# Expert loop of a hybrid decoder trunk: gate and up weights in runs of 1024 columns, and the scatter moved behind the next expert's first gate run

## The chip, the cores and the metric

One Trainium2 chip, one core of it. The time is the device time of one execution in microseconds (us). Five engines work side by side and wait for each other through semaphores: TensorE (PE, matrix products into PSUM), VectorE (DVE), ScalarE (ACT), GpSimd (POOL) and SyncE (SP, which here starts nearly all transfers).

## The reference

Two layers on 256 tokens of width 1024. The part that the change touches is the channel mixer of the second layer, a mixture of eight experts, of which each token uses two:

```python
def moe_swiglu(x, router_w, router_b, w_gate_up, w_down):
    t = x.reshape(bsz * s, d)
    logits = (t @ router_w).astype(jnp.float32) + router_b.astype(jnp.float32)
    top_vals, top_idx = lax.top_k(logits, TOP_K)
    top_w = jax.nn.softmax(top_vals, axis=-1)
    gates = jnp.sum(jax.nn.one_hot(top_idx, N_EXPERTS, dtype=jnp.float32) * top_w[..., None], axis=1)
    out = jnp.zeros((bsz * s, d), jnp.float32)
    for e in range(N_EXPERTS):
        out = out + gates[:, e:e + 1] * swiglu(t, w_gate_up[e], w_down[e]).astype(jnp.float32)
    return out.astype(x.dtype).reshape(bsz, s, d)
```

`swiglu` is `(silu(g) * u) @ w_down`, with g and u the two halves of `x @ w_gate_up`. The hidden width of an expert is 3584, so an expert has 1024 x 7168 gate and up weights and 3584 x 1024 down weights, 44.0 MB in float32, and the eight have 352 MB.

## The kernel before

The kernel runs the trunk (two token mixers, two attentions, a dense SwiGLU) in a fixed order without loops, and then a hardware loop over the eight experts (`Fori(0, NE)` on each engine). One pass of the loop works on one expert.

**Tokens.** Router results give each expert at most 128 tokens in a pass. `gather(0)` and `gather(1)` (L1005) multiply the tokens with a 0/1 matrix `pick` and so fetch the next expert's tokens, four feature tiles each; ACT (`xg_high`, L1323) and DVE (`xg_low`, L1872) split them into a high and a low part, `xg_hi` and `xg_lo`. The result of an expert, `ye`, is added to the tokens in `h` by four matmuls with the transposed and weighted `pick` (`gT`), each followed by an addition on DVE. This is the scatter, `add` in the plan (L1091 on PE, L1955 on DVE).

**Weights.** They come in chunks of 128 x 2048 values (1 MB) into seven buffers (`raw_e`: `ring`, `memT`, `v`, `trigT`). Each chunk is worked on as two halves of 1024 columns. For each half ACT writes the high part `w_hi` (L639) and DVE the low part `w_lo` (L642), and PE forms three products with it (`three`, L726 to L728: high by high, low of the weights by high, high of the weights by low). There are six slots for halves, so the splits run at most six halves ahead of PE: the split of half u waits until PE is done with half u-6 (L636). A chunk's buffer is loaded anew by SP once DVE has split its second half (L672). An expert has 84 halves. A half feeds six matmuls of 512 columns.

**Order within a pass** (`make_plan`, L169 to L191): 14 gate/up blocks `gu(b)` of 256 gate and 256 up columns (4 halves each, one PSUM bank), the transposes `eT` of two blocks' results after every second one, `down(0)` behind block 9, after the last block `gather(0)`, the last `eT`, `gT` and `down(1)`, then `gather(1)` and the four `add`. At each block ACT computes silu of the gate half (L1353) and DVE multiplies by the up half into `h1` (L1926). ACT and DVE split up to four halves beyond the end of a block (`AHEAD_H`) before they wait for its result. At the end of a pass they split what is left of the next expert's first six halves, 88 and 89 in the count of the pass, and jump back. At the top of its pass DVE first computes `pickg` (L1913, two instructions) and `pick` of the next expert (L1917, two), and only then splits half 6.

The chunks of gate and up weights are fetched as two transfers of 128 x 4 x 256 values, so in contiguous rows of 1 KB; those of down weights in one transfer with rows of 4 KB (`source`, L567 to L574).

Of the kernel before, what the change touches and what calls it, by code (L numbers as in the profile page):

```python
# [23 lines left out]
ALU = mybir.AluOpType  # L24
# [8 lines left out]
L = 2  # L33
# [29 lines left out]
EBLK = FE // 256  # L63
# [41 lines left out]
def make_plan():  # L105
# [66 lines left out]
    def gu(b):  # L172
        add([("gu", b)], [(("egu", b, c), True, None) for c in range(2) for _ in range(2)])
# [5 lines left out]
    gu(0)  # L179
    for b in range(1, EBLK):  # L180
        gu(b)
        if b % 2 == 0:
            add([("eT", b // 2 - 1)])
        if b == EPIECES[0][1] + 1:
            down(0)
    add([("eT", EBLK // 2 - 1)])
    add([("gT",)])
    down(1)
    for t in range(TT):
        for n in range(2):  # L190
            add([("add", t, n)])  # L191
# [8 lines left out]
EPIECES = ((0, 8), (8, 14))  # L200
TRUNK, EXPERT = make_plan()
PLAN, LOOP = TRUNK.names, EXPERT.names
AT = {name: i for i, name in enumerate(PLAN)}
LAT = {name: len(PLAN) + j for j, name in enumerate(LOOP)}
PER = len(LOOP)
# [37 lines left out]
def trunk_kernel(nc, a, out):  # L243
    with ExitStack() as ctx:
# [84 lines left out]
        h1 = fa.cut(4 * 256).rearrange("p (b n) -> p b n", b=4)  # L329
        xTf = fa.cut(KD * T).rearrange("p (k n) -> p k n", k=KD)  # L330
# [224 lines left out]
        def source(src, e=None):  # L555

            def tiles(w):
                return w.rearrange("(k p) n -> p k n", p=P)

            kind = src[0]  # L560
            if kind == "a":
                _, name, l, n0, c = src
                return 4, [(0, tiles(a[name][l])[:, 4 * c:4 * c + 4, n0:n0 + BLK])]
            if kind == "c":
                _, name, l, n0 = src
                return 8, [(0, tiles(a[name][l])[:, :, n0:n0 + 256])]
            if kind in ("fgu", "egu"):  # L567
                _, b, c = src
                w, f = (a["ffn_w_gate_up"][0], FF) if kind == "fgu" else (a["moe_w_gate_up"][0, e], FE)
                return 4, [(256 * g, tiles(w)[:, 4 * c:4 * c + 4, g * f + 256 * b:g * f + 256 * b + 256])  # L570
                           for g in range(2)]
# [132 lines left out]
        def _(pe):  # L704
# [319 lines left out]
            def expert(it):  # L1024
# [14 lines left out]
                for name in LOOP:  # L1039
                    if name[0] == "gu":  # L1040
                        b = name[1]
                        if b == 0:
                            pe.wait_ge(xg_lo_ready, it * 2 + 2)
                        o = lbegin(name)
                        for c in range(4):
                            w_h, w_l, done = loaded()
                            for k in range(2):
                                kk = 2 * c + k
                                w = slice(k * BLK, (k + 1) * BLK)
                                ins = three(o, xg_hi[:, kk, :], xg_lo[:, kk, :], w_h[:, w], w_l[:, w], kk == 0,  # L1050
                                            kk == KD - 1)
                            ins.then_inc(part_done if done[0] == "part" else mm_done, 1)
                        if b == EBLK - 1:

                            pe.wait_ge(pick_ready, it + 2)
                            pe.wait_ge(ga_read, it * 2 + 2)
                            gather(0)
                    elif name[0] == "eT":
                        i = name[1]
                        o = lbegin(name)  # L1060
                        pe.wait_ge(h1_ready, it * EBLK + (h1_0 + 2 * i + 2))
                        for b in range(2):
                            for f in range(2):
                                ins = pe.transpose(o[:, (2 * b + f) * P:(2 * b + f + 1) * P],  # L1064
                                                   h1[:, (2 * i + b) % 4, f * P:(f + 1) * P], ident[:, :])
                        ins.then_inc(mm_done, 1)
                    elif name[0] == "gT":
                        o = lbegin(name)
                        pe.wait_ge(pickg_ready, it + 1)
                        for t in range(TT):  # L1070
                            ins = pe.transpose(o[:, t * P:(t + 1) * P], pickg[:, t, :], ident[:, :])
                        ins.then_inc(mm_done, 1)
                    elif name[0] == "edn" and name[2] == 0:
                        piece = name[1]
                        lo, hi = EPIECES[piece]
                        os = [lbegin(("edn", piece, n)) for n in range(2)]
                        for f in range(2 * (hi - lo)):
                            if f % 4 == 0:
                                pe.wait_ge(a_lo_ready, it * (EBLK // 2) + (a_0 + (lo // 2 + f // 4 + 1)))
# [11 lines left out]
                    elif name[0] == "add":  # L1091
                        _, t, n = name
                        o = lbegin(name)
                        if t == 0 and n == 0:
                            pe.wait_ge(gT_ready, it + 1)
                            pe.wait_ge(ye_ready, it * 4 + 4)
                        pe.matmul(o, gT[:, t, :], ye[:, n * BLK:(n + 1) * BLK], start=True, stop=True).then_inc(mm_done, 1)
# [3 lines left out]
            with pe.If(most > P):  # L1101
                with pe.Fori(0, NE) as e:
                    expert(e + NE)


        @block.scalar
        def _(act):
# [224 lines left out]
            h1_0, a_0 = 2 * FBLK, FBLK + L * H  # L1332

            def expert(it):
# [12 lines left out]
                for name in LOOP:  # L1347
                    i = LAT[name]
                    if name[0] == "gu":
                        b = name[1]  # L1350
                        act.wait_ge(h1_ready, it * EBLK + (h1_0 + b - 3))
                        o = lresult(name)
                        nc.scalar.activation(sil[:, b % 4, :], o[:, 0:256], ACT.Silu).then_inc(sil_ready, 1)  # L1353
                    elif name[0] == "eT":
# [4 lines left out]
                                             ACT.Copy).then_inc(a_hi_ready, 1)  # L1359
                    elif name[0] == "edn" and name[1] == 0:  # L1360
# [3 lines left out]
                        act.wait_ge(ye_ready, it * 4 + n + 1)  # L1364
                        act.sem_inc(bank_free[i % RING_BANKS], 1)
                    elif name[0] == "gT":
                        ahead(name)
                        act.wait_ge(ga_done, it * 2 + 3)
                        xg_high(0)
                    elif name == ("edn", 1, 1):  # L1370
                        ahead(name)
                        act.wait_ge(ga_done, it * 2 + 4)
                        xg_high(1)
# [13 lines left out]
        def _(dve):  # L1387
# [492 lines left out]

            split.first_experts(2, 5)
# [7 lines left out]
            def expert(it):  # L1889
# [30 lines left out]
                for name in LOOP:  # L1920
                    if name[0] == "gu":
                        b = name[1]
                        ahead(name)
                        dve.wait_ge(sil_ready, it * EBLK + (sil_0 + b + 1))
                        o = bank(LAT[name])
                        V.tensor_tensor(h1[:, b % 4, :], sil[:, b % 4, :], o[:, 256:512], ALU.mult).then_inc(h1_ready, 1)  # L1926
                        dve.wait_ge(h1_ready, it * EBLK + (h1_0 + b + 1))
                        lfree(name)
                    elif name[0] == "eT":
# [3 lines left out]
                        dve.wait_ge(a_hi_ready, it * (EBLK // 2) + (a_0 + j + 1))  # L1933
# [3 lines left out]
                        dve.wait_ge(a_lo_ready, it * (EBLK // 2) + (a_0 + j + 1))  # L1937
                        lfree(name)
                    elif name[0] == "edn" and name[1] == 1:
                        n_ = name[2]  # L1940
                        o = lresult(name)
                        dve.wait_ge(ye_ready, it * 4 + (2 + n_))
                        dst = ye[:, n_ * BLK:(n_ + 1) * BLK]
                        V.tensor_tensor(dst, dst, o, ALU.add).then_inc(ye_ready, 1)
                        dve.wait_ge(ye_ready, it * 4 + (3 + n_))
                        lfree(name)
                        if n_ == 1:
                            xg_low(1, it * 2 + 4)
                    elif name[0] == "gT":
# [4 lines left out]
                        xg_low(0, it * 2 + 3)  # L1954
                    elif name[0] == "add":  # L1955
                        _, t, n_ = name
                        o = lresult(name)
                        dst = h[:, t, n_ * BLK:(n_ + 1) * BLK]
                        llink(V.tensor_tensor(dst, dst, o, ALU.add))  # L1959
                        lfree(name)  # L1960
# [3 lines left out]
                assert k[0] == DVE_STEPS, k[0]  # L1964

# [3 lines left out]
            with dve.If(most > P):  # L1969
                with dve.Fori(0, NE) as e:  # L1970
                    expert(e + NE)
            for _ in range(2 * TT):
# [170 lines left out]
```

## Time and profile before

| | |
|---|---|
| median of 3 runs | 2049.83 us (2049.78 to 2052.05) |
| time of the profiled execution | 2049.28 us |
| its span, first to last instruction | 2047.5 us |
| PE busy | 1835.6 us, 90% |
| DVE busy | 1618.5 us, 79% |
| ACT busy | 1114.2 us, 54% |
| one pass of the expert loop | 133.3 us: PE restarts inside the second pass at 1112.33 us and inside the eighth at 1911.99 us |

The eight passes fill the span from 971.72 us to about 2037 us. Each share of busy time is an average over stages with different limits, so the question is which engine stands where, and what ends its wait. A busy matmul row lasts longer (0.39 us) than the distance from one to the next (0.227 us), since they are pipelined; the work of PE is counted by distances of starts. "issue" is idle time for which the profile names no releaser.

### The profile page before, as it was taken

To read this page: it belongs to the slowest core of one execution; us is meant where nothing else is said; L and a number is where in the kernel's file an instruction comes from. 1 tells how busy PE (TensorE), PEld (TensorE's weight loads), DVE (VectorE), ACT (ScalarE), POOL (GpSimd) and SP (SyncE) were. 2 spreads that over 40 slices of the span, in tenths; PEclk is the share of its full clock that TensorE was granted. 3 is DMA by queue.
4 is the path that set the end of the run, shared out by engine and by line. 5 is a ranking of instruction groups with operands and counts; after the bars stand their busy time and mean duration, and the time that the engine had idled before them with its cause. 6 is when DMAs were issued, how large, how long until landed. Compare 5 with 4: busy or idle time off the path is not lost.

```text
span 2047.5 us, 27558 instructions
## 1 busy us (share of the span) xinstructions
PE 1835.6 (90%) x8555; PEld 1493.0 (73%) x8555; DVE 1618.5 (79%) x2018; ACT 1114.2 (54%) x1334; POOL 373.7 (18%) x650
## 2 busy tenths in 40 slices
PE   6667789899988887888998999999999999899996
PEld 6446578788875565787887887878878778788785
DVE  6999875555567998655887987879888888798787
ACT  4212244444442223342776776867767777587675
POOL 4754400299103453011000000000000000000000
PEclk9888899999998888997999999999999999999998
DMA  7133343355543234435998998989989999899894
GB/s 217 65 104 101 124 149 131 118 190 186 188 143 121 83 100 136 155 104 185 318 371 269 365 349 284 374 277 367 350 282 367 336 309 373 267 367 351 285 373 158
DMA packets 355202, 480.70 MB, mean 235 GB/s; under 512 B 11628, under 2 KB 295684, under 8 KB 355092
## 3 DMA queue, kind: packets, MB, share of 16 engines
q1 hardware_dynamic: 353536, 476.10, 68.9%
q0 software_dynamic: 736, 2.13, 0.4%
q10 hardware_dynamic: 820, 1.26, 0.2%
q8 instruction: 38, 0.62, 0.1%
q14 instruction: 72, 0.59, 0.1%
HBM read 478.40 MB, written 1.05 MB: 234 GB/s over the span
## 4 chain that ended last, share of the span: by engine, by line
PE 55%; DVE 27%; issue 11%; ACT 2%; POOL 2%; DMA 1%; DVEq 1%; ACTq 0%; POOLq 0%; SPq 0%
PE ps L726 16%; PE ps L727 15%; PE ps L728 15%; DVE w_lo L642 9%; DVE arena L498 3%; DVE w_lo L621 3%; PE ps L729 1%; PE ps L730 1%; PE ps L731 1%; DVE arena L1629 1%; DVE h L1959 1%; DVE arena L1610 1%; PE ps L1064 1%; DVE a_lo L1934 1%; PE ps L795 1%
## 5 line engine op out<-in xcount | busy, mean ns | idle before, releaser
L726 PE MATMUL ps<-w_hi,x_hi 128*128 128x512 f32 x1264 | 519.1, 411 | 116.2 <-DVE w_lo L621 81.6
L727 PE MATMUL ps<-w_lo,x_hi 128*128 128x512 f32 x1264 | 507.1, 401 | 0.0
L728 PE MATMUL ps<-w_hi,x_lo 128*128 128x512 f32 x1264 | 506.1, 400 | 0.0
L726 PEld LDWEIGHTS ps<-w_hi,x_hi 128*128 128x128 f32 x1264 | 247.5, 196 | 175.0 <-issue 91.5
L642 DVE TENSOR_TENSOR w_lo<-ring,w_hi 128x1024 fp32r<-128x1024 f32 x294 | 346.9, 1228 | 35.5 <-ACT w_hi L639 28.7
L621 DVE TENSOR_TENSOR w_lo<-ring,w_hi 128x2048 fp32r<-128x2048 f32 x97 | 238.9, 2473 | 118.7 <-ACT w_hi L618 116.3
L618 ACT ACTIVATE w_hi<-ring 128x2048 fp32r<-128x2048 f32 x97 | 185.6, 1915 | 221.9 <-PE ps L728 150.8
L639 ACT ACTIVATE w_hi<-ring 128x1024 fp32r<-128x1024 f32 x288 | 288.6, 1052 | 21.5 <-PE ps L728 19.0
L728 PEld LDWEIGHTS ps<-w_hi,x_lo 128*128 128x128 f32 x1264 | 246.5, 195 | 54.1
L727 PEld LDWEIGHTS ps<-w_lo,x_hi 128*128 128x128 f32 x1264 | 247.4, 196 | 51.7 <-issue 1.7
L726 PE MATMUL ps<-w_hi,a_hi 128*128 128x512 f32 x696 | 273.9, 394 | 3.3 <-DVE w_lo L621 3.3
L727 PE MATMUL ps<-w_lo,a_hi 128*128 128x512 f32 x696 | 271.5, 390 | 0.0
L728 PE MATMUL ps<-w_hi,a_lo 128*128 128x512 f32 x696 | 271.4, 390 | 0.0
L2043 POOL TENSOR_TENSOR rstd<-ssq 128x1 f32<-128x1 f32 x14 | 4.1, 291 | 1405.7 <-ACT hn L1151 1401.5
L642 DVE TENSOR_TENSOR w_lo<-trigT,w_hi 128x1024 fp32r<-128x1024 f32 x192 | 226.5, 1221 | 10.6 <-ACT w_hi L639 5.1
L639 ACT ACTIVATE w_hi<-trigT 128x1024 fp32r<-128x1024 f32 x192 | 194.0, 1053 | 14.2 <-PE ps L728 14.2
L726 PEld LDWEIGHTS ps<-w_hi,a_hi 128*128 128x128 f32 x696 | 131.2, 188 | 32.3 <-issue 5.7
L728 PEld LDWEIGHTS ps<-w_hi,a_lo 128*128 128x128 f32 x696 | 131.1, 188 | 27.6
L727 PEld LDWEIGHTS ps<-w_lo,a_hi 128*128 128x128 f32 x696 | 131.2, 188 | 26.7
L498 DVE SCALAR_TENSOR_TENSOR arena<-arena,taps 128x256 f32<-128x256 f32 x180 | 133.0, 781 | 3.3 <-DVE arena L1610 3.3
L1353 ACT ACTIVATE arena<-ps 128x256 f32<-128x256 f32 x112 | 43.0, 384 | 163.0 <-PE ps L728 162.9
L642 DVE TENSOR_TENSOR w_lo<-memT,w_hi 128x1024 fp32r<-128x1024 f32 x96 | 113.2, 1220 | 7.3 <-ACT w_hi L639 5.0
(271 smaller groups left out, 2498.6 us busy)
## 6 DMA issues: line engine op xcount, KB each, us to landing
ring<-in_moe_w_gate_up SPq DMA_DIRECT2D x214, 512.0 KB
trigT<-in_moe_w_gate_up SPq DMA_DIRECT2D x112, 512.0 KB
trigT<-in_moe_w_down SPq DMA_DIRECT2D x40, 1024.0 KB
ring<-in_moe_w_down SPq DMA_DIRECT2D x40, 1024.0 KB
memT<-in_moe_w_gate_up SPq DMA_DIRECT2D x64, 512.0 KB
v<-in_moe_w_gate_up SPq DMA_DIRECT2D x64, 512.0 KB
ring<-in_w_in SPq DMA_DIRECT2D x28, 1024.0 KB
ring<-in_ffn_w_gate_up SPq DMA_DIRECT2D x44, 512.0 KB
```

The source lines that it names most:

```text
L498: return E.scalar_tensor_tensor(conv[:, c, :], src, w, conv[:, c, :], ALU.mult, ALU.add)
L618: self.eng.activation(w_hi[:, m % SPLITS, :], ring[:, n % RAW, :], ACT.Copy).then_inc(hi_done, 1)
L621: self.eng.tensor_tensor(w_lo[:, m % SPLITS, :], ring[:, n % RAW, :], w_hi[:, m % SPLITS, :].bitcast(F32), ALU.subtract).then_inc(low_done ...
L639: self.eng.activation(hi, src, ACT.Copy).then_inc(hi_done, 1)
L642: self.eng.tensor_tensor(lo, src, hi.bitcast(F32), ALU.subtract).then_inc(low_done[self.who], 1)
L726: pe.matmul(o, hi, w_h, start=start, stop=False)
L727: pe.matmul(o, hi, w_l, start=False, stop=False)
L728: return pe.matmul(o, lo, w_h, start=False, stop=stop)
L729: pe.matmul(o, w_h, hi, start=start, stop=False)
L730: pe.matmul(o, w_h, lo, start=False, stop=False)
L731: return pe.matmul(o, w_l, hi, start=False, stop=stop)
L1353: nc.scalar.activation(sil[:, b % 4, :], o[:, 0:256], ACT.Silu).then_inc(sil_ready, 1)
```

## The change

The gate and up columns are no longer taken in 14 mixed blocks but in eight runs (`RUNS`): gate columns 0 to 1023, up columns 0 to 1023, and so on, the last pair with 512 columns. A run of 1024 columns has 8 halves and fills two PSUM banks. Each of its chunks is one transfer with rows of 4 KB (2 KB in the last pair). Silu and the multiplication work on 512 columns at a time, 7 of each in a pass in place of 14. The transposes come in pairs behind the next gate run. Both gathers stand behind the last up run. The scatter of an expert is executed in the next pass, behind the first gate run; the first pass scatters a zeroed `ye`, and a scatter behind the loop, in an If/Else block, takes the last expert's.

```diff
-    gu(0)
-    for b in range(1, EBLK):
-        gu(b)
-        if b % 2 == 0:
-            add([("eT", b // 2 - 1)])
-        if b == EPIECES[0][1] + 1:
+    for i in range(EGRP):
+        gu(2 * i)
+        if i == 0:
+            for t in range(TT):
+                for n in range(2):
+                    add([("add", t, n)])
+        if i > 0:
+            add([("eT", 2 * i - 2)])
+            add([("eT", 2 * i - 1)])
+        gu(2 * i + 1)
+        if i == 2:
             down(0)
-    add([("eT", EBLK // 2 - 1)])
     add([("gT",)])
+    add([("eT", EJ - 1)])
     down(1)
-    for t in range(TT):
-        for n in range(2):
-            add([("add", t, n)])
...
+RUNS = [(g, c0, cols) for c0, cols in ((0, 1024), (1024, 1024), (2048, 1024), (3072, 512)) for g in range(2)]
...
+            if kind == "egu":
+                _, r, c = src
+                g, c0, cols = RUNS[r]
+                k = CHUNK // cols
+                return k, [(0, tiles(a["moe_w_gate_up"][0, e])[:, k * c:k * c + k, g * FE + c0:g * FE + c0 + cols])]
...
+                        if r == len(RUNS) - 1:
                             pe.wait_ge(pick_ready, it + 2)
                             pe.wait_ge(ga_read, it * 2 + 2)
-                            gather(0)
+                            for i in range(2):
+                                gather(i)
...
-                        if piece == 1:
-                            gather(1)
...
+            def scatter(it):
+
+                pe.wait_ge(gT_ready, it + 1)
+                pe.wait_ge(ye_ready, it * 4 + 4)
+                for name in SCATTER:
+                    _, t, n = name
+                    i = LAT[name]
+                    pe.wait_ge(bank_free[i % RING_BANKS], it * (PER // RING_BANKS) + i // RING_BANKS)
+                    pe.matmul(bank(i), gT[:, t, :], ye[:, n * BLK:(n + 1) * BLK], start=True,
+                              stop=True).then_inc(mm_done, 1)
...
             with pe.If(most > P):
                 with pe.Fori(0, NE) as e:
                     expert(e + NE)
+                scatter(2 * NE)
+            with pe.Else():
+                scatter(NE)
...
+            link(V.memset(ye, 0.0))
+            V.sem_inc(ye_ready, 4)
+            link(V.memset(gT[:, :, :], 0.0))
+            V.sem_inc(gT_ready, 1)
             split.first_experts(2, 5)
...
                         lfree(name)
+                        if j == EJ - 1:
+                            for k_ in range(2):
+                                xg_low(k_, it * 2 + (3 + k_))
```

The last instructions of a pass on DVE, before. `x_lo` is `xg_low(1)`, `h` is the scatter's addition, the two rows of `w_lo` are halves 88 and 89:

```order
L1944 TENSOR_TENSOR arena<-arena,ps 128x512
L1945 REGISTER_ALU
L1874 REGISTER_ALU
L1875 TENSOR_TENSOR x_lo<-ps,x_hi 128x512
L1905 REGISTER_ALU
L1959 TENSOR_TENSOR h<-h,ps 128x512
...
L642 TENSOR_TENSOR w_lo<-ring,w_hi 128x1024
L641 REGISTER_ALU
L642 TENSOR_TENSOR w_lo<-ring,w_hi 128x1024
L1967 REGISTER_ALU
L1967 COMPARE_AND_BRANCH
```

The same place after the change:

```order
L1972 TENSOR_TENSOR arena<-arena,ps 128x512
L1973 REGISTER_ALU
L654 REGISTER_ALU
L655 TENSOR_TENSOR w_lo<-ring,w_hi 128x1024
L654 REGISTER_ALU
L655 TENSOR_TENSOR w_lo<-ring,w_hi 128x1024
L2006 REGISTER_ALU
L2006 COMPARE_AND_BRANCH
```

One `xg_low` and the four additions have left the end of the pass; the jump follows the two splits in both. On PE the end of a pass, before, with `gather(1)` (L1010) and the scatter (L1097) between the last product of `down(1)` and the jump:

```order
L727 MATMUL ps<-w_lo,a_hi 128x512
L728 MATMUL ps<-w_hi,a_lo 128x512
L1010 MATMUL ps<-arena,hn 128x128 x8
L1096 ISA
L1097 MATMUL ps<-arena 128x512 x4
L1099 REGISTER_ALU
L1099 COMPARE_AND_BRANCH
```

And where the scatter stands on PE after the change, between the last product of the first gate run and the first of the first up run:

```order
L740 MATMUL ps<-w_lo,x_hi 128x512
L741 MATMUL ps<-w_hi,x_lo 128x512
L1111 REGISTER_ALU
L1112 ISA
L1117 MATMUL ps<-arena 128x512 x4
L1042 REGISTER_ALU
L614 REGISTER_ALU
L739 MATMUL ps<-w_hi,x_hi 128x512
```

So PE now goes from the last product of `down(1)` straight to the jump and the next expert's first product. At the top of a pass DVE has the same instructions as before up to the split of half 6, and behind it splits halves 6 to 11 before the scatter's additions. Ahead of its loop DVE has four instructions more (two memsets and two semaphore steps).

## Rows read from the trace of the kernel before

**Rows 1.** Waits in one pass: engine, line, waited for, us, times, longest.

```profile
ACT arena L1353 <- PE ps L728: 21.1, 13, 7.7
ACT w_hi L639 <- PE ps L728: 5.0, 17, 0.4
DVE w_lo L642 <- ACT w_hi L639: 4.8, 11, 2.5
PE ps L726 <- DVE w_lo L642: 4.2, 1, 4.2
```

**Rows 2.** PE at one boundary, in order of time: start, us, what, idle before.

```profile
1493.72 1.95 PE L1010 MATMUL ps<-arena,hn 128*128 128x128 f32 x16
1496.25 3.70 PE L1097 MATMUL ps<-arena 128*128 128x512 f32 x8 [0.58 <-DVE arena L1944]
1499.39 0.80 PE L726 MATMUL ps<-w_hi,x_hi 128*128 128x512 f32 x1
1500.03 0.40 PE L727 MATMUL ps<-w_lo,x_hi 128*128 128x512 f32 x1
...
1507.77 0.39 PE L728 MATMUL ps<-w_hi,x_lo 128*128 128x512 f32 x1
1512.59 0.80 PE L726 MATMUL ps<-w_hi,x_hi 128*128 128x512 f32 x1 [4.44 <-DVE w_lo L642]
```

**Rows 3.** The last eT on PE, then DVE up to the next pass, in order.

```profile
1476.66 0.66 PE L1064 MATMUL ps<-ident,arena 128*128 128x128 f32 x4 [0.24 <-DVE arena L1926]
...
1480.55 2.36 DVE L642 TENSOR_TENSOR w_lo<-memT,w_hi 128x1024 fp32r<-128x1024 f32 x2 [0.22 <-DVE x_lo L1875]
...
1495.51 0.69 DVE L1944 TENSOR_TENSOR arena<-arena,ps 128x512 f32<-128x512 f32 x1 [0.64 <-DVE arena L1944]
...
1496.41 0.69 DVE L1875 TENSOR_TENSOR x_lo<-ps,x_hi 128x512 fp32r<-128x512 f32 x1 [0.22 <-ACT x_hi L1324]
...
1501.05 2.36 DVE L642 TENSOR_TENSOR w_lo<-ring,w_hi 128x1024 fp32r<-128x1024 f32 x2 [0.22 <-DVE h L1959]
...
1505.53 0.35 DVE L1913 TENSOR_SCALAR arena<-arena 128x128 f32<-128x128 f32 x1 [2.13 <-issue]
...
1510.19 0.35 DVE L1917 TENSOR_SCALAR arena<-arena 128x128 f32<-128x128 f32 x1 [3.77 <-issue]
...
1511.31 2.36 DVE L642 TENSOR_TENSOR w_lo<-memT,w_hi 128x1024 fp32r<-128x1024 f32 x2 [0.24 <-DVE arena L1917]
```

**Rows 4.** DVE at another boundary, the last.

```profile
1904.83 0.35 DVE L1913 TENSOR_SCALAR arena<-arena 128x128 f32<-128x128 f32 x1 [1.86 <-issue]
...
1909.60 0.34 DVE L1917 TENSOR_SCALAR arena<-arena 128x128 f32<-128x128 f32 x1 [3.88 <-issue]
```

**Rows 5.** DVE at the top of the first pass, which no jump precedes.

```profile
974.21 0.35 DVE L1917 TENSOR_SCALAR arena<-arena 128x128 f32<-128x128 f32 x1 [0.38 <-DVE arena L1913]
```

**Rows 6.** PE at its first product of the first pass.

```profile
971.72 0.79 PE L726 MATMUL ps<-w_hi,x_hi 128*128 128x512 f32 x1 [2.43 <-DVE x_lo L1875]
```

**Rows 7.** Stretches: us, busy of PE, PEld, DVE, ACT, POOL, granted clock, DMA share, GB/s.

```profile
1511.00:1511.50 0.50, 0.00 (x0) 0.00 (x0) 0.26 (x2) 0.00 (x0) 0.00 (x0) 0.52 0.00 0
1517.50:1518.00 0.50, 0.50 (x3) 0.41 (x2) 0.50 (x2) 0.00 (x0) 0.00 (x0) 0.66 1.10 381
1536.00:1540.00 4.00, 4.00 (x19) 3.28 (x19) 3.68 (x4) 3.72 (x4) 0.00 (x0) 1.00 1.10 348
1552.00:1556.00 4.00, 4.00 (x19) 3.33 (x18) 3.77 (x5) 3.85 (x5) 0.00 (x0) 1.00 1.03 410
```

**Rows 8.** The end of the last pass, in order of time.

```profile
2026.38 1.95 PE L1010 MATMUL ps<-arena,hn 128*128 128x128 f32 x16
...
2032.78 0.69 DVE L1959 TENSOR_TENSOR h<-h,ps 128x512 f32<-128x512 f32 x1 [0.22 <-PE ps L1097]
2033.69 2.36 DVE L642 TENSOR_TENSOR w_lo<-ring,w_hi 128x1024 fp32r<-128x1024 f32 x2 [0.22 <-DVE h L1959]
2036.81 0.63 ACT L1151 ACTIVATE hn<-h 128x512 f32<-128x512 f32 x1 [5.96 <-DVEq L1973]
```

More of the change, by code:

```diff
@@ L170, in make_plan, with gu @@
     add = loop.add
-    def gu(b):
-        add([("gu", b)], [(("egu", b, c), True, None) for c in range(2) for _ in range(2)])
+    def gu(r):
+        _, _, cols = RUNS[r]
+        add([("gu", r, n) for n in range(cols // BLK)],
+            [(("egu", r, c), True, None) for c in range(KD * cols // CHUNK) for _ in range(2)])
     def down(k):
@@ L204 @@
 LAT = {name: len(PLAN) + j for j, name in enumerate(LOOP)}
+SCATTER = [name for name in LOOP if name[0] == "add"]
 PER = len(LOOP)
@@ L1060, in expert @@
                         o = lbegin(name)
[L1061 to L1065, printed above, removed]
+                        pe.wait_ge(h1_ready, it * EJ + (h1_0 + i + 1))
+                        for f in range(4):
+                            ins = pe.transpose(o[:, f * P:(f + 1) * P], h1e[:, i % 2, f * P:(f + 1) * P], ident[:, :])
                         ins.then_inc(mm_done, 1)
@@ L1088, in expert @@
                                 ins.then_inc(part_done, 1)
-                        if piece == 1:
-                            gather(1)
[L1091 to L1097, printed above, removed]
+                    elif name == SCATTER[0]:
+                        scatter(it)
+            def scatter(it):
[7 more added lines that the diff above has]
+                              stop=True).then_inc(mm_done, 1)
             with pe.Fori(0, NE) as e:
@@ L1359, in expert @@
                                              ACT.Copy).then_inc(a_hi_ready, 1)
+                        if j == EJ - 1:
+                            for k in range(2):
+                                act.wait_ge(ga_done, it * 2 + (3 + k))
+                                xg_high(k)
                     elif name[0] == "edn" and name[1] == 0:
@@ L1920, in expert @@
                 for name in LOOP:
[L1921 to L1927, printed above, removed]
+                    if name[0] == "gu" and RUNS[name[1]][0] == 1:
+                        j = name[1] - 1 + name[2]
+                        o = lresult(name)
+                        dve.wait_ge(sil_ready, it * EJ + (sil_0 + j + 1))
+                        V.tensor_tensor(h1e[:, j % 2, :], sil_e[:, j % 2, :], o, ALU.mult).then_inc(h1_ready, 1)
+                        dve.wait_ge(h1_ready, it * EJ + (h1_0 + j + 1))
                         lfree(name)
@@ L1953, in expert @@
                         lfree(name)
-                        xg_low(0, it * 2 + 3)
                     elif name[0] == "add":
[L1956 to L1960, printed above, removed]
+                        lresult(name)
+                        scatter(it, name, LAT[name], llink)
                 while nxt[0] < EH + HSLOTS:
@@ L1964, in expert, with scatter, last_scatter, done @@
                 assert k[0] == DVE_STEPS, k[0]
+            def scatter(it, name, i, done):
+                _, t, n_ = name
+                dve.wait_ge(mm_done, it * PER + i + 1)
+                dst = h[:, t, n_ * BLK:(n_ + 1) * BLK]
+                done(V.tensor_tensor(dst, dst, bank(LAT[name]), ALU.add))
+                V.sem_inc(bank_free[LAT[name] % RING_BANKS], 1)
+            def last_scatter(it):
+                for k, name in enumerate(SCATTER):
+                    def done(ins):
+                        ins.then_inc(dve_step, 1)
+                        dve.wait_ge(dve_step, it * DVE_STEPS + (base + k + 1))
+                    scatter(it, name, len(PLAN) + k, done)
             DVE_STEPS = 2 * TT + 1 + 2 * TT
@@ L1971, in _ @@
                     expert(e + NE)
+                last_scatter(2 * NE)
+            with dve.Else():
+                last_scatter(NE)
             for _ in range(2 * TT):
```

74 lines of the change are left out of this document (37 added, 37 removed).

## The prediction

> **What bounds the kernel now.** I read three views, in this order. The waits of one pass of the expert loop [rows 1] show an engine that nearly never waits: PE stands once for 4.2 us, for a low part from DVE. ACT waits 21.1 us for PE before its silu and 5.0 us for a free slot, so it is ahead. No row names a transfer. Second, the order of time at a boundary [rows 2]: outside of it PE issues a product every 0.228 us (34 distances between 1500.03 and 1507.77). The pass is therefore bound by PE except in one place, and there by DVE. That place is the start of an expert: PE ends the 36 products of the six halves split in advance and then stands 4.44 us for half 6. Third, DVE in the same stretch [rows 3]. It has split half 89 by 1503.41, jumps back, stands 2.13 us before `pickg` and 3.77 us before `pick`, and starts half 6 at 1511.31, 7.90 us after 1503.41. At the last boundary the stands are 1.86 and 3.88 us [rows 4], nearly the same sum; in the first pass, without a jump, the second is 0.38 us [rows 5]. So both belong to the jump. After PE's stand the granted clock is at the low level, 1.2 GHz: it falls at 1511.0, during the stand, and is back at 1517.7 [rows 7], 5.1 us after PE has restarted. Products are then 0.43 us apart instead of 0.228, which costs some 2.5 us per pass.
>
> The page Runtime: NRT & Kernel Launch of the Trainium skill (Instruction fetch mechanics) says that a taken branch out of the loaded window makes an engine fetch instructions first, in blocks of 256, and that PE holds four times as many as the others. The trace agrees for DVE [rows 3, 5] and shows no such stand on PE [rows 2]. By that rule PE's bare jump after the change would cost nothing.
>
> **Longer rows.** The stretch loading 1 KB rows moves 348 GB/s at a DMA share of 1.10, the one loading 4 KB rows 410 GB/s at 1.03 [rows 7]. So the change will raise the rate of gate and up loads by up to 18%. I price this at nothing. An expert has 29.4 MB of gate and up and 14.7 MB of down weights: 84.4 + 35.8 = 120.2 us at these rates, against 133.3 us per pass. Seven buffers cover the stretches in which PE asks for more, and ACT's waits name PE only. The cover ends if a pass falls below 120 us, which this change does not do.
>
> **Wider evacuations.** Seven silu and seven multiplications of 512 columns in place of 14 of 256 save ACT and DVE a few us per pass, beside PE's work. After a run DVE has four halves ready, 24 products or 5.5 us of PE. It then does two multiplications, in the pairs with transposes also two `a_lo`, at 0.69 + 0.22 us each (the size of the `h` rows) [rows 8], 3.6 us, and one split of 1.2 us: 4.8 us, and PE has the transposes too. So no new wait. If DVE came late, this would be the first place to break. The last `eT` no longer waits for `h1`: 0.24 us saved [rows 3].
>
> **The moved scatter.** I follow one boundary from the end of the last product of `down(1)`, T = 1493.72, to PE's restart with half 6. Before, it is 18.87 us: gather 1.95, wait 0.58, scatter 3.14 (1496.25 to 1499.39), 36 products with a slow first one 8.8, stand 4.44 [rows 2]. All these terms but the restart are cover, since DVE sets the restart. After:
> - DVE ends its second addition to `ye` at T + 2.48 before (1495.51 + 0.69) [rows 3]. Both `xg_low` now stand ahead of the twelve splits of `down(1)`, and the `gT` copy no longer does. One more is 0.69 + 0.22, the copy saves about as much less 0.2, and `gT`'s transposes now precede `eT`, so `down(1)` starts some 0.2 nearer to it: T + 2.9.
> - wait 0.21, splits of 88 and 89 2.36, then 7.90 as before to the split of half 6, and 1.28 until PE restarts.
> - Four more instructions stand ahead of DVE's loop. The second stand begins right behind `pickg`; if instructions come in pieces of fixed place, it now begins inside `pickg`, and its second instruction (0.54) comes behind the stand. I take it, since the steady sum in [rows 3, 4] speaks for pieces; without it the term is 0.
> - Sum: 2.9 + 0.2 + 2.36 + 7.90 + 0.54 + 1.28 = 15.2 us. PE's 36 products need 8.2 of it, so PE stands 7.0 us in place of 4.44 + 0.58.
> - Gather (1.95) and scatter (3.14, and 0.41 for the slow product behind it, 0.64 apart in place of 0.228) are PE's work as before, but now where PE has no wait to fill. They add 5.5: 20.7 us against 18.87.
>
> So each turn is 1.8 us longer, less the 0.24 above and some 0.2 for paired transposes: +1.3 us, seven times, +9.2. The idea that the scatter hides behind products fails, since PE does scatter and products alike. What the move takes away is work that filled PE's wait for DVE. DVE gets 4.6 us shorter at the boundary, PE's cover 5.7 us.
>
> What is queued behind the moved step is harmless. PE's first up run waits until the scatter is done, and its halves 8 to 11 (5.5 us) are split before DVE turns to the additions (3.6 us). ACT needs two silu to free the banks, within the scatter's 3.1 us. SP gets fewer transfers to start and waits for the same splits.
>
> **First and last pass.** The first pass scatters zeros: 3.14 + 0.41, on the path, since PE is not starved there. Its memsets fall into idle time. The eighth pass saves 0.4 without paying a boundary. At the end, before, 2026.38 to 2036.81 is 10.4 us from the last product to the norm [rows 8]. After: 3.1 to the start of the splits, 3.1 for leaving the loop (2033.69 to 2036.81), four additions at 0.91: 9.8. A second stand of 3.8 is possible, and the If has one jump more; I take +1 between -0.6 and +3.
>
> **Sum**: 9.2 + 3.55 - 0.4 + 1 = +13.3 us on the profiled execution's 2049.28 us. The median of the three runs is 0.55 above it: 2063.
>
> **Rivals.**
> (a) Not slower: PE itself stands at its jump. Gather and scatter covered it until now (5.7 us), so the trace bounds it only by that. If it is over some 2.5 us, the clock falls there (it is low after a stand of 2.43 in the first pass too) [rows 6], the 36 products run partly slow inside time that PE would wait anyway, and the later stand is too short to lower the clock again. That gives back up to 2.5 us in each of seven turns, -17: 2045.5. Against it: no break in PE's products behind the jump at 1499.39. 10%.
> (b) DVE arrives better than reckoned: its splits in `down(1)` end on time, and the 0.54 does not come. Some 1.3 us less per turn: 2054. 14%.
> (c) DVE's second stand falls behind half 6 or 7, where splits in advance hide it: 7 x (3.6 + 0.5) less, 2034. It needs another cut of the pieces than four instructions suggest. 5%.
> (d) The change does what it says and transfers were the hidden limit. Then the 84.4 us of gate and up loads set those stretches, where PE's own work is 336 products, 76.6 us, and some transposes: up to 5 us per pass, 2063 - 40 = 2023. No wait in [rows 1] bears it out. 2%.
> (e) DVE stands a third time, 3.6 us more per turn: 2088. 4%.
>
> **Chances and range.** The forecast has 65%. Its own range: the low clock after a stand of 7 us may last 1 us more or less than 5.1 (-6 to +5 in seven turns), the 0.54 (-4), the 0.4 on DVE (-3), the end (-1.6 to +2): 2053 to 2072. With (a) and (b) it reaches down to 2045; (c), (d), (e) stay out, and so do tails. A measurement of this kernel tells 0.2%, 4.1 us, from no change. Slower by more: the forecast, (e) and 0.09 of (b), 0.78. Same: 0.05 of (b) and half of (a), 0.10. Faster: half of (a), (c), (d), 0.12.
>
> **What would show it.** In the waits of a pass PE's stand for `w_lo` grows from 4.2 to about 7 us. DVE's two stands keep a sum of about 5.9 and the second moves ahead of the second `pickg`. There is no idle time on PE at the scatter, and the distance of restarts is 134.6 us in place of 133.3. Gate and up loads run at 400 GB/s or more, with idle stretches of DMA in place of faster passes. It would be wrong if PE breaks off right behind its jump, if the stand at half 6 is under 5 us, or if DVE is late behind an up run.

## The result and the profile after

The changed kernel takes **2068.91 us** (median of 4 runs, 2067.87 to 2072.33), the kernel before 2050.94 us in the same comparison (median of 4). The ratio is 1.0088, 95% interval 1.0071 to 1.0106: slower by 0.9%, some 18 us. The forecast was 2063 us, the range 2045 to 2072. The profiled execution took 2067.87 us, 18.6 more than that of before, and its span is 2066.2 us.

The waits of one pass (1390 to 1523 us; engine, line, waited for, us, times, longest), to be read against [rows 1]:

```profile
ACT w_hi L652 <- PE ps L741: 15.3, 48, 1.6
ACT L1377 <- PE ps L741: 11.5, 1, 11.5
...
PE ps L739 <- DVE w_lo L655: 8.1, 1, 8.1
DVE arena L1939 <- issue: 7.6, 1, 7.6
```

PE still stands once, for the same low part, but 8.1 us in place of 4.2. ACT waits for PE (its silu, L1377, and free slots), and nobody waits for a transfer. A new row names DVE at `pickg` (L1939), idle for 7.6 us with no releaser.

The boundary on PE in order of time, answering to [rows 2]:

```profile
1505.35 0.39 PE L739 MATMUL ps<-w_hi,x_hi 128*128 128x512 f32 x1
...
1513.29 0.39 PE L741 MATMUL ps<-w_hi,x_lo 128*128 128x512 f32 x1
1521.76 0.80 PE L739 MATMUL ps<-w_hi,x_hi 128*128 128x512 f32 x1 [8.08 <-DVE w_lo L655]
```

T, as in the prediction the end of the last product of `down(1)`, is 1505.35 here. The 36 products run on at 0.227 us with no break behind PE's jump, and then PE stands 8.08 us; in the seven turns 8.02 to 8.46, against 4.19 to 4.46 before. T to restart is 16.5 us on average, and was 18.8.

DVE over the same boundary, answering to [rows 3]:

```profile
1506.30 0.68 DVE L1972 TENSOR_TENSOR arena<-arena,ps 128x512 f32<-128x512 f32 x1
1507.27 0.69 DVE L1972 TENSOR_TENSOR arena<-arena,ps 128x512 f32<-128x512 f32 x1 [0.29 <-DVE arena L1972]
1508.18 2.36 DVE L655 TENSOR_TENSOR w_lo<-ring,w_hi 128x1024 fp32r<-128x1024 f32 x2 [0.23 <-DVE arena L1972]
1518.19 0.35 DVE L1939 TENSOR_SCALAR arena<-arena 128x128 f32<-128x128 f32 x1 [7.65 <-issue]
1518.73 0.35 DVE L1939 TENSOR_SCALAR arena<-arena 128x128 f32<-128x128 f32 x1 [0.19 <-DVE arena L1939]
1519.36 0.34 DVE L1943 TENSOR_SCALAR arena<-arena 128x128 f32<-128x128 f32 x1 [0.29 <-DVE arena L1939]
...
1520.48 2.36 DVE L655 TENSOR_TENSOR w_lo<-memT,w_hi 128x1024 fp32r<-128x1024 f32 x2 [0.24 <-DVE arena L1943]
```

The two stands of before, 2.13 ahead of `pickg` and 3.77 ahead of `pick`, are one of 7.65 ahead of the first `pickg` (7.58 to 8.02 in the seven turns). From the end of half 89 to half 6 it is 9.94 us (1510.54 to 1520.48); before it was 7.90.

What the DMA engines do beside it, in stretches (columns as in [rows 7]), first before, then after:

```profile
1501.00:1503.00 2.00, 2.00 (x10) 1.64 (x9) 1.95 (x2) 1.54 (x2) 0.00 (x0) 1.00 0.82 257
1503.00:1505.00 2.00, 2.00 (x10) 1.68 (x9) 0.41 (x1) 1.98 (x3) 0.00 (x0) 1.00 0.14 25
1505.00:1507.00 2.00, 2.00 (x10) 1.65 (x10) 0.69 (x2) 1.99 (x3) 0.00 (x0) 1.00 0.98 342
```

```profile
1509.00:1511.00 2.00, 2.00 (x10) 1.67 (x9) 1.54 (x2) 2.00 (x3) 0.00 (x0) 1.00 1.02 412
1511.00:1513.00 2.00, 2.00 (x10) 1.67 (x9) 0.00 (x0) 1.83 (x3) 0.00 (x0) 1.00 1.01 393
1513.00:1515.00 2.00, 0.68 (x3) 0.21 (x2) 0.00 (x0) 1.47 (x2) 0.00 (x0) 1.00 0.98 371
1515.00:1517.00 2.00, 0.00 (x0) 0.00 (x0) 0.00 (x0) 0.00 (x0) 0.00 (x0) 1.00 0.29 119
```

Before, DVE ended half 89 at 1503.41, when the loads had just paused (share 0.14). Now it ends it at 1510.54, with loads at a share of 1.0 until 1515. This observation became theory C below.

The end of the last pass, answering to [rows 8]. T was 2046.16 here:

```profile
2048.87 3.67 PE L1117 MATMUL ps<-arena 128*128 128x512 f32 x8 [2.55 <-DVE arena L1972]
...
2055.48 0.63 ACT L1175 ACTIVATE hn<-h 128x512 f32<-128x512 f32 x1 [8.07 <-DVEq L2015]
```

9.32 us from the last product to the norm, 10.43 before.

### The profile page after: what moved, and what is told of

It is laid out like the page before. It is cut to its first block, busy times and chain, and to the rows that moved or that the text cites. A ratio compares the mean times of both kernels' runs of the same rounds, so it can differ in the third digit from the quotient of the medians.

```text
span 2066.2 us, 26912 instructions
## 1 busy us (share of the span) xinstructions
PE 1833.8 (89%) x8563; PEld 1493.7 (72%) x8563; DVE 1611.7 (78%) x1968; ACT 1133.5 (55%) x1278; POOL 373.1 (18%) x650
## 3 DMA queue, kind: packets, MB, share of 16 engines
q0 software_dynamic: 736, 2.13, 0.4%
HBM read 478.40 MB, written 1.05 MB: 232 GB/s over the span
## 4 chain that ended last, share of the span: by engine, by line
PE 69%; DVE 18%; issue 7%; POOL 2%; ACT 2%; DMA 1%; DVEq 0%; ACTq 0%; POOLq 0%; SPq 0%
PE ps L739 19%; PE ps L740 19%; PE ps L741 19%; DVE arena L507 4%; DVE w_lo L634 3%; DVE w_lo L655 3%; PE ps L1023 2%; PE ps L1117 1%; DVE arena L1651 1%; PE ps L742 1%; PE ps L743 1%; PE ps L744 1%; PE ps L1082 1%; DVE arena L1632 1%; PE ps L808 1%
## 5 line engine op out<-in xcount | busy, mean ns | idle before, releaser
L655 DVE TENSOR_TENSOR w_lo<-ring,w_hi 128x1024 fp32r<-128x1024 f32 x294 | 342.4, 1226 | 7.7 <-DVE a_lo L1959 5.3
L652 ACT ACTIVATE w_hi<-ring 128x1024 fp32r<-128x1024 f32 x288 | 294.9, 1060 | 52.0 <-PE ps L741 52.0
L652 ACT ACTIVATE w_hi<-trigT 128x1024 fp32r<-128x1024 f32 x192 | 200.4, 1062 | 40.8 <-PE ps L741 37.1
L1190 ACT ACTIVATE arena<-ps 128x512 f32<-128x512 f32 x40 | 23.8, 596 | 167.4 <-PE ps L741 132.0
```

The costliest lines, as they stand in the source:

```text
L652: self.eng.activation(hi, src, ACT.Copy).then_inc(hi_done, 1)
L655: self.eng.tensor_tensor(lo, src, hi.bitcast(F32), ALU.subtract).then_inc(low_done[self.who], 1)
L1190: nc.scalar.activation(dst, o[:, 0:512], func, scale=scale).then_inc(sema, 1)
```

## The experiments

Three theories. **A**: DVE stands at its jump because it fetches instructions in pieces of 256 that begin at fixed places of the program, and its loop lies across three pieces. **B**: the stands belong to the jump itself or to register work. **C**: the fetch takes longer, the busier the DMA engines are with weights. The built programs have, on DVE, 1462 instructions ahead of the loop and 292 in it before, 1466 and 282 after. A turn is one round of the loop, from T to the next T; seven of them hold a jump.

The pads are tiny memsets of a spare tile on DVE ahead of its loop, here with n = 4:

```diff
+        spare = sb("spare", [P, 16])
...
             V.sem_inc(pick_ready, 1)
+            for k in range(4):
+                V.memset(spare[:, k:k + 1], 0.0)
```

### Four, and sixteen, memsets in the kernel before

> The kernel before, with nothing changed but four memsets of a spare column on DVE ahead of the expert loop (0.3 us in all), as many instructions as the change puts there. Theory A (DVE stands at its jump because it fetches instructions in pieces of fixed place, and the loop lies across three pieces): the second stand moves ahead of the first pickg and joins the first, as in the changed kernel; pickg and pick (2 to 3 of their four instructions, 0.5 to 1.5 us) come behind it, so PE stands 5.0 to 6.0 us at half 6 in place of 4.4 and a turn is 0.5 to 1.5 us longer: 2053 to 2061 us. Theory B (the stands belong to the jump and to the register work at the top of the pass, and the place of an instruction does not matter): stands of 2.1 and 3.8 us as before, time the same as before within 0.1%, 2050 us.

> The kernel before with sixteen such memsets ahead of the loop on DVE. Theory A: the loop then begins at offset 10 of a piece of 256 instructions in place of 250, its 292 instructions lie in two pieces in place of three, both of which DVE still holds when it jumps back. Then both stands of DVE are gone (under 0.5 us), PE does not stand at half 6 (under 1 us), its clock stays high, and each of seven turns loses 4.4 to 7 us: 1998 to 2020 us. Theory B: stands of 2.1 and 3.8 us stay, PE stands 4.4 us, time as before within 0.1%: 2050 us. Between them: only one of the stands goes, 1 to 4 us per turn less, 2022 to 2043 us.

Four: 2052.19 us (12 runs) against 2050.5, ratio 1.0009 (0.9999 to 1.0018). The stands did join, as A says, but the time moved by less than can be told, and stays under the 2053 to 2061 us that were expected:

```profile
1515.02 0.35 DVE L1916 TENSOR_SCALAR arena<-arena 128x128 f32<-128x128 f32 x1 [6.27 <-issue]
```

PE's stand was 5.1 to 5.7 us. From the end of half 89 (1508.75) to half 6 (1517.32) it is 8.57 us, with the loop in the same place as after the change, where it is 9.94. So the place alone leaves 1.4 us per turn unexplained.

Sixteen: **2001.75 us**, ratio 0.9753 (0.9736 to 0.9770). Nothing stands any more between half 89 and half 6:

```profile
1483.20 2.36 DVE L643 TENSOR_TENSOR w_lo<-ring,w_hi 128x1024 fp32r<-128x1024 f32 x2 [0.22 <-DVE h L1962]
1485.48 0.34 DVE L1916 TENSOR_SCALAR arena<-arena 128x128 f32<-128x128 f32 x1
...
1486.65 0.35 DVE L1920 TENSOR_SCALAR arena<-arena 128x128 f32<-128x128 f32 x1 [0.29 <-DVE arena L1916]
...
1487.77 2.36 DVE L643 TENSOR_TENSOR w_lo<-memT,w_hi 128x1024 fp32r<-128x1024 f32 x2 [0.24 <-DVE arena L1920]
```

Sixteen useless instructions make the kernel some 50 us faster. The fetches are in the profile too, in the list of DMA queues (packets, MB, share). First the kernel before, then with sixteen memsets:

```profile
q14 instruction: 72, 0.59, 0.1%
```

```profile
q14 instruction: 37, 0.30, 0.0%
```

35 packets are gone, five for each of the seven turns. B falls.

### One, two and sixteen memsets in the changed kernel

> The changed kernel with one memset of a spare column ahead of DVE's expert loop. By the place of DVE's stands the end of a piece of 256 instructions lies behind the loop's second instruction in the changed kernel. One instruction more puts it behind the first: the loop still lies in three pieces, the stand of 7.7 us ahead of pickg stays: 2069 us, within 0.2% of the changed kernel. If only the number of instructions ahead mattered gradually, it would lie between 2069 and 2000.

> The same with two memsets. Pieces of 256: the loop now begins exactly at a piece's start and its 282 instructions lie in two, so all of the gain of sixteen comes at once: no stand of DVE at its jump, no stand of PE over 1 us at half 6, 2000 us. If the place that I read from the stands is off by one or two: 2069 us as with one memset.

> The changed kernel with sixteen such memsets ahead of the loop on DVE. Theory A: the loop begins at offset 14 in place of 254 and its 282 instructions lie in two pieces; the joined stand of 7.8 us ahead of pickg is gone, PE does not stand at half 6 (8.2 us in each of seven turns now), its clock stays high (about 3 us more per turn), so 9 to 11.5 us per turn less: 1988 to 2006 us. Then the moved scatter no longer costs anything against the kernel before with sixteen memsets, as PE does the same work in both, save the 3.5 us of the first pass's zero scatter. Theory B: 2069 us, as the changed kernel.

One: 2071.67 us, ratio 1.0111 (1.0096 to 1.0127). Two: **2001.16 us**, 0.9765 (0.9750 to 0.9780). Sixteen: 1999.58 us, 0.9757 (0.9739 to 0.9774). The second instruction is worth 70 us, the next fourteen nothing that can be told. DVE at `pickg` with one, then with two:

```profile
1521.25 0.35 DVE L1942 TENSOR_SCALAR arena<-arena 128x128 f32<-128x128 f32 x1 [8.04 <-issue]
```

```profile
1481.58 2.36 DVE L656 TENSOR_TENSOR w_lo<-ring,w_hi 128x1024 fp32r<-128x1024 f32 x2 [0.22 <-DVE arena L1975]
1483.85 0.34 DVE L1942 TENSOR_SCALAR arena<-arena 128x128 f32<-128x128 f32 x1
```

So A is settled, and with it the edge of a piece: it lay right behind the loop's second instruction in the changed kernel, and right behind the sixth, the second of `pickg`, in the kernel before, whose loop begins four instructions earlier. Also, a turn with sixteen memsets takes 125.7 us before (T at 1098.84 and 1978.97, seven turns) and 125.5 with the whole change (1098.34 and 1851.53, six). Without a fetch, the change costs next to nothing per turn.

### The rows, with and without the fetch

Chunks of gate and up weights fetched again in rows of 1 KB, the order of work as in the change. The counts that a chunk's completion is waited for change with it, which the lines below leave out:

```diff
-                return k, [(0, tiles(a["moe_w_gate_up"][0, e])[:, k * c:k * c + k, g * FE + c0:g * FE + c0 + cols])]
+                return k, [(p0, tiles(a["moe_w_gate_up"][0, e])[:, k * c:k * c + k, g * FE + c0 + p0:g * FE + c0 + p0 + 256])
+                           for p0 in range(0, cols, 256)]
```

> The changed kernel, but its gate and up chunks fetched again in rows of 1 KB (four transfers of 256 columns each per chunk, two for the 512-column runs), the order of the work left alone. My reading: transfers end no wait, so the rows are worth nothing: 2069 us within 0.2%, with gate and up stretches at 350 GB/s in place of 390. Rival (longer rows hide part of the loss, transfers are a limit in the gate and up stretches): slower than the changed kernel by 5 us or more, 2074 us or above, with waits for transfers on ACT.

> The changed kernel with sixteen memsets, its gate and up chunks fetched in rows of 1 KB. The rows cost 8.8 us in the changed kernel, where DVE's stand grew from 7.7 to 9.5 us. If they act only through the fetch that shares the DMA engines with them, they cost nothing where DVE fetches nothing: 1999.6 us within 0.2%, the turn 125.7 us. If they limit the gate and up stretches themselves: 2006 us or more, with waits of ACT for transfers.

2077.73 us, ratio 1.0142 (1.0124 to 1.0159), 9 us (by the ratios 11) above the changed kernel: my reading fell. But the rival's waits for transfers didn't come either. DVE's stand grew, with the DMA engines full beside it until about 1522, 2 us before its end:

```profile
1524.11 0.35 DVE L1940 TENSOR_SCALAR arena<-arena 128x128 f32<-128x128 f32 x1 [9.48 <-issue]
```

```profile
1518.00:1520.00 2.00, 0.00 (x0) 0.00 (x0) 0.00 (x0) 0.85 (x1) 0.00 (x0) 1.00 1.10 346
1520.00:1522.00 2.00, 0.00 (x0) 0.00 (x0) 0.00 (x0) 0.00 (x0) 0.00 (x0) 0.81 1.10 348
```

With sixteen memsets the same rows cost nothing that can be told: 2001.45 us (0.9768, 0.9753 to 0.9782) against 1999.58. Transfers limit no stretch; what they cost, they cost through the fetch. One thing is mixed in here: four transfers per chunk lengthen SP's loop from 128 to 280 instructions, and queue 14 has 103 packets in place of 70, so SP fetches at its jump as well (with sixteen memsets the count is 69 in place of 35, and there SP's fetch costs nothing). Which share of the extra 1.8 us is SP's fetch, and which the weights', these two runs don't tell.

### Half of the loads

```diff
-                return k, [(0, tiles(a["moe_w_gate_up"][0, e])[:, k * c:k * c + k, g * FE + c0:g * FE + c0 + cols])]
+                return k, [(0, tiles(a["moe_w_gate_up"][0, e])[:, k * c:k * c + k, g * FE + c0:g * FE + c0 + cols // 2])]
```

> The changed kernel, but only the first half of the columns of each gate and up chunk is fetched, so gate and up loads move half the bytes; the order of all engines is the same, and the other half of a chunk's columns is what the buffer held before. It leaves out half of these weights, so the result is not the reference's. Theory C (DVE's fetch of instructions shares the 16 DMA engines with the loads: the stand was 2.1 us to the first piece where the DMA share was 0.14, and the joined one is 7.7 where it is 1.0 to 0.7): with the loads done sooner the joined stand falls to 6.2 us or less, as in the kernel before with four memsets, and a turn is 1.3 to 1.8 us shorter: 2056 to 2060 us. Rival (the longer stand comes from where the instructions lie or from the moved scatter, not from the loads): stand of 7.7 us, 2069 us.

2051.52 us (10 runs), ratio 1.0009 (1.0000 to 1.0019), 17 us below the changed kernel and 5 below what C expected. The kernel leaves out half of the gate and up weights, so its result is not the reference's. No instruction is elsewhere, only bytes are gone:

```profile
1510.59 0.35 DVE L1939 TENSOR_SCALAR arena<-arena 128x128 f32<-128x128 f32 x1 [5.08 <-issue]
```

The mean DMA share within the stand was 0.36 here, 0.52 in the kernel before with four memsets (6.27), 0.66 in the changed kernel (7.65) and 0.93 with 1 KB rows (9.48): C holds in its sign, and is larger than I put it.

### The runs alone

The change without the moved scatter: both of its gathers and the scatter stand where they stood before, without the memsets, so that DVE's loop begins at the same place as before. Not shown are the second `xg` splits on ACT and DVE, which go back with `gather(1)`, and the scatter behind the loop, which is gone.

```diff
-        if i == 0:
-            for t in range(TT):
-                for n in range(2):
-                    add([("add", t, n)])
...
     down(1)
+    for t in range(TT):
+        for n in range(2):
+            add([("add", t, n)])
...
-                            for i in range(2):
-                                gather(i)
+                            gather(0)
...
+                        if piece == 1:
+                            gather(1)
...
-            link(V.memset(ye, 0.0))
-            V.sem_inc(ye_ready, 4)
-            link(V.memset(gT[:, :, :], 0.0))
-            V.sem_inc(gT_ready, 1)
```

> The runs of 1024 columns, wide evacuations and paired transposes as in the change, but gather(1) and the scatter at the end of the pass as before, and no memsets, so DVE's loop begins at the same place of a piece as in the kernel before. If the runs themselves cost nothing but the 0.44 us per turn that they save, and the stands stay at 2.1 and 3.8 us: 2046 us. If the loads, which now keep the DMA engines busy at the boundary, lengthen DVE's first stand by about 1.3 us (theory C): 2.9 to 3.5 us in place of 2.1, PE's stand at half 6 4.9 to 5.8 us in place of 4.4, 2050 to 2057 us. If the loss of the whole change lay in the runs: 2069 us.

**2034.79 us**, ratio 0.9945 (0.9931 to 0.9958), below all of the expected cases. DVE at the boundary, and two stretches around it:

```profile
1498.29 0.35 DVE L1935 TENSOR_SCALAR arena<-arena 128x128 f32<-128x128 f32 x1 [0.85 <-issue]
1498.83 0.35 DVE L1935 TENSOR_SCALAR arena<-arena 128x128 f32<-128x128 f32 x1 [0.19 <-DVE arena L1935]
1500.87 0.35 DVE L1939 TENSOR_SCALAR arena<-arena 128x128 f32<-128x128 f32 x1 [1.69 <-issue]
```

```profile
1495.00:1497.00 2.00, 2.00 (x10) 1.65 (x10) 1.92 (x2) 1.99 (x3) 0.00 (x0) 1.00 0.01 4
1497.00:1499.00 2.00, 2.00 (x11) 1.65 (x10) 0.96 (x3) 2.00 (x3) 0.00 (x0) 1.00 0.23 29
```

Here C works the other way. The loads, quicker in longer rows, have landed by 1495, and DVE's jump meets idle DMA engines. It ends half 89 at 1497.44, and its first stand is 0.85 us (0.84 to 1.04 in the seven turns), the second 1.58 to 3.27. So by the ratios the runs bring 0.55%, some 11 us, and the moved scatter takes away 1.4%, some 29 us.

> The runs alone (gather(1) and scatter at the end of the pass) with four memsets of a spare column ahead of DVE's loop, so that the loop lies in the pieces as in the changed kernel. Theory C (the fetch is as long as the loads that run beside it are busy, and the moved scatter lets DVE jump while they are): DVE still jumps after the loads have landed, so the joined stand is 3.0 to 4.5 us and not 7.7, PE's stand 3.0 to 4.5 us: 2036 to 2045 us. Rival (the stand of 7.7 us comes from where the loop begins): a joined stand of 6 us or more, 2055 us or more.

2038.71 us, ratio 0.9956 (0.9943 to 0.9970). The stands join and stay short:

```profile
1501.31 0.34 DVE L1938 TENSOR_SCALAR arena<-arena 128x128 f32<-128x128 f32 x1 [3.43 <-issue]
```

2.98 to 4.79 us in the seven turns, against 7.58 to 8.02 with the loop in the same place and the scatter moved. The place of the loop is worth 2 to 4 us, about what the intervals can tell; the rest comes with the move.

The traces also have the packets of the fetch, in queue 14. In the five kernels with a joined stand two packets come ahead of `pickg`. In the turn near 1500 us:

| | DMA share in the stand | first packet starts, from the end of half 89 | from there to the start of the second | from the end of the second to `pickg` | stand |
|---|---|---|---|---|---|
| runs alone, four memsets | 0.61 | -1.2 us | 2.8 us | 1.45 us | 3.43 us |
| half of the loads | 0.36 | -0.8 | 4.1 | 1.46 | 5.08 |
| before, four memsets | 0.52 | +0.3 | 4.0 | 1.54 | 6.27 |
| changed kernel | 0.66 | +1.4 | 4.4 | 1.55 | 7.65 |
| 1 KB rows | 0.93 | +1.9 | 5.7 | 1.56 | 9.48 |

These packets last 0.3 to 0.5 us in all five, and the way from the second to `pickg` hardly changes. What grows with the stand is the time until a packet starts. In the first two kernels the fetch begins while DVE still splits half 89, so the stand is shorter than the fetch.

### The fastest

> The runs alone with sixteen memsets: no fetch at the jump. A turn is that of the kernel before with sixteen memsets (125.7 us), less 0.24 us for eT's wait and some 0.2 for paired transposes: 1997 to 2000 us. If the moved scatter hid something of its own, this would be slower than the changed kernel with sixteen memsets (1999.6 us) by more than 0.2%.

> The changed kernel with sixteen memsets, and pickg and pick computed behind the scatter's additions in place of at the top of the pass, so that DVE goes from its jump straight to half 6. It saves DVE 2.3 us ahead of half 6, so PE's stand of 0.5 us there goes, in seven turns: 1995 to 1998 us. If that stand was not DVE's but the jump's of another engine, no difference: 1999.6 us.

The edit of the second, on top of the change and sixteen memsets:

```diff
                     elif name[0] == "add":
                         lresult(name)
                         scatter(it, name, LAT[name], llink)
+                        if name == SCATTER[-1]:
+                            picks()
```

where `picks()` holds the six lines of `pickg` and `pick` from the top of the pass. The runs alone with sixteen memsets: **1995.17 us**, ratio 0.9743 (0.9729 to 0.9756), 2 us below what was expected. The late `pick`: 1995.89 us, the same ratio and interval, and PE has no stand at half 6. Its turn is the shortest, 124.7 us (T at 1103.49 and 1851.93, six turns) against 125.4 (1094.61 and 1972.22, seven), but it pays for the zero scatter of the first pass. Both beat the kernel before by 2.6%.

## Why the prediction was right, and where it was wrong

**Right: the sign and the range; the mechanism in part, and partly by luck.** The time lies in the range, 6 us above the forecast. PE stands at half 6, DVE sets the restart, and scatter and gather are PE's work wherever they stand: behind the restart a pass grew by 4.3 us. But DVE also ended half 89 earlier after T, by 4.5 us (5.19 in place of 9.67 on average). So this exchange, which was the larger part of the predicted +1.3 us per turn (+0.8), came out even, at -0.1. All of the 2.1 us by which a turn grew is the stretch from half 89 to half 6, 10.05 us in place of 7.83, for which it had put 0.54. By the experiments the forecast's two parts missed in opposite ways: the runs, put at some -4 us, bring 11, and the move, put at some +17, takes 29. Their sum hides it.

Rival (a) is out: PE's products run on behind its jump (1505.35 to 1513.29 above), though its loop has 667 instructions. That agrees with the Trainium skill (Runtime: NRT & Kernel Launch, Instruction fetch mechanics), by which PE holds four times as many instructions as the others. Rivals (c) and (e) did not come, and DVE was not late behind an up run. Of (b) the first half came: DVE ended half 89 at T + 5.19, not the T + 5.5 of the sum; the longer fetch hid it.

**Wrong: the jump as a constant.** The term "7.90 as before", with 0.54 for an instruction inside `pickg`, gives 8.44; it measured 9.94. I put the second stand inside `pickg`; it is ahead of both. Above all the fetch is no constant. The sum of 5.9 us, steady over the turns of before, agrees with every turn meeting much the same loads. The scatter's four additions on DVE stood ahead of its jump and gave the loads time to land; the runs alone, where `gather(1)` and the scatter are back, and the half loads show it. T to restart became 16.5 us, not 15.2: some 9 us in seven turns. The distance of restarts is 135.4 us, where 134.6 was to show it.

**Wrong: longer rows "priced at nothing".** The argument that no engine waits for a transfer was true and did not suffice, since an instruction fetch takes longer beside them and shows as "issue". In the kernel with the runs alone, they and the wider evacuations are worth some 11 us. Within the change, going back to 1 KB rows costs 9 to 11 us, and nothing that can be told once DVE fetches nothing. Rival (d), transfers as the hidden limit of the stretches, is ruled out by the same pair.

**Smaller terms.** From the restart to the next T the terms were scatter and gather, 5.5, less the 0.44 saved: +5.1 us. Measured is +4.3 (118.84 on average, 114.50 before). In three of the seven turns PE's clock, lowered in the longer stand, was back sooner after the restart, and these three have the short distances, 118.2 to 118.3 us against 119.1 to 119.5. This is one of them, back at about 1525.1, 3.3 us behind the restart at 1521.76, where it had been some 5:

```profile
1524.50:1525.00 0.50, 0.50 (x3) 0.40 (x2) 0.50 (x1) 0.00 (x0) 0.00 (x0) 0.50 0.92 287
1525.00:1525.50 0.50, 0.50 (x4) 0.42 (x3) 0.50 (x2) 0.00 (x0) 0.00 (x0) 0.89 0.94 360
```

The first pass grew by 4.7 us, not 3.55: I had charged its scatter, but not the second gather, which now lies ahead of its T (1.95). The first product came 0.5 us later, but 0.36 of that stands on PE at 963 us already, ahead of the memsets. These did fall into idle time: DVE's wait ahead of its first `xg_low` shrank from 3.53 to 1.76 us. The end was 1.1 us shorter, where I had taken 1 us longer. In all: 7 x (4.34 - 2.26) + 4.67 + 0.51 - 1.05 = 18.7 us, against 18.6 measured and 13.3 forecast.

**Missed altogether.** The prediction quotes blocks of 256 and did not ask what follows for the loop. By where it begins, a loop of 292 or 282 instructions lies in three blocks or in two, and in two nothing is fetched at a jump, as the runs with sixteen and with two memsets show. That is worth some 50 us before and 68 after, more than anything that the change moves.

## What to carry to other kernels

Where an engine stands at a loop's jump with "issue" as the reason, as DVE does here, count the loop's instructions and find the edge of a piece by adding instructions ahead of it. If the loop fits into two pieces of 256 from where it begins, a few useless instructions ahead of it can remove the whole stand; if it doesn't fit, see to it that the jump meets idle DMA engines. And before work is moved away from such a place, ask what it gave time to: here the scatter on DVE gave the loads time to land. That it also filled PE's wait mattered less, as DVE came earlier by as much.

## What the runs showed of the hardware

- DVE's program is fetched in pieces at fixed places: one instruction more ahead of the loop took 70 us away (2071.67 to 2001.16 us). The Trainium skill states the size, 256, and that two pieces are held (Runtime: NRT & Kernel Launch, Instruction fetch mechanics); the stands of DVE agree with both. It also says that the sequencer drives its own DMA queue to fetch the next page. Here 35 packets of queue 14 are gone with DVE's stands; by the counts with 1 KB rows, SP's fetches stand under the same number.
- The length of a fetch depends on the weights that move beside it: with half of the gate and up bytes and the same instructions, the stand is 2.6 us shorter. In numbers, the first stand is 0.85 us where the DMA share was 0.0 (its packet started 1.2 us before the end of half 89), the joined stand 5.1 us at 0.36, 7.65 at 0.66 and 9.48 at 0.93 (this last with SP's fetches beside it). The mean share is no formula: with the DMA engines idle at the moment of the jump and busy right after, a joined stand of 2.98 us (the runs alone with four memsets) had a share of 0.59.
- A packet of the fetch mostly lasts 0.3 to 0.5 us, beside busy engines and idle ones (at most 1.1 us at a boundary, in the runs alone). A joined stand beside engines idle at the jump is still 2.98 us, and up to 6.5 us more (9.48) come from packets that start later. Not settled is what a packet waits for before it starts.
